# First tile by four row blocks, and pooling's projection first in the gates' stage with a new order on GpSimd

**Profile.** The page is one execution under the profiler, slowest core; times in us unless marked ns, Lnnn a source line. Parts: engine busy times, 40 slices in busy tenths (PEclk is TensorE's granted clock), DMA queues, the critical chain, the costliest instruction groups (busy, mean ns, idle before and its releaser), DMA issues.

```text
span 1896.7 us, 28253 instructions; the slowest of 8 cores (1893.6 to 1896.7 us)
## 1 busy us (share of the span) xinstructions
PE 1873.0 (99%) x9504; PEld 894.1 (47%) x9504; DVE 885.5 (47%) x1698; ACT 647.0 (34%) x1168; POOL 619.3 (33%) x784
## 2 busy tenths in 40 slices
PE   7999999999999999999999999999999999999998
PEld 4455444444445544444444554444444455444443
DVE  4454662355455555225635455423473555533225
ACT  4355143122435504222244551422223454141122
POOL 3347513122034751222104574222201466321220
PEclk9999999999999999999999999999999999999999
DMA  9652584475834357536773455645566334652432
GB/s 298 123 102 48 153 167 78 68 165 116 186 67 79 69 133 155 89 68 144 147 167 54 78 120 127 128 72 110 129 162 132 56 58 88 153 93 49 86 67 89
DMA packets 39882, 212.09 MB, mean 112 GB/s; under 512 B 4544, under 2 KB 4800, under 8 KB 23232
## 3 DMA queue, kind: packets, MB, share of 16 engines
q0 software_dynamic: 17856, 130.03, 40.1%
q1 hardware_dynamic: 21888, 80.25, 12.5%
HBM read 319.32 MB, written 17.83 MB: 178 GB/s over the span
## 4 chain that ended last, share of the span: by engine, by line
PE 96%; POOL 1%; DMA 1%; issue 1%; DVE 1%; ACT 0%; SPq 0%; DVEq 0%; POOLq 0%; ACTq 0%
PE ps L434 92%; PE ps L440 2%; PE ps L499 1%; PE ps L512 1%; PE ps L500 1%; DMA gx<-x 1%; POOL ptmp L1092 1%; PE ps L487 0%; PE ps L479 0%; DVE xn L823 0%; POOL pbf L1097 0%; POOL ptmp L1096 0%; ACT ring L705 0%; POOL stat L1071 0%; SPq L365 0%
## 5 line engine op out<-in xcount | busy, mean ns | idle before, releaser
L434 PE MATMUL ps<-ring,mem 128*128 128x512 bf16 x2048 | 446.3, 379 | 0.0
L434 PE MATMUL ps<-sgh,ring 128*128 128x512 bf16 x2048 | 445.3, 379 | 0.0
L434 PE MATMUL ps<-ring,hT 128*128 128x512 bf16 x1792 | 404.3, 381 | 2.6 <-DVE ring L887 1.9
L434 PE MATMUL ps<-hT,ring 128*128 128x512 bf16 x1536 | 364.4, 380 | 3.4 <-ACT ring L705 2.8
L434 PEld LDWEIGHTS ps<-sgh,ring 128*128 128x128 bf16 x2048 | 199.8, 98 | 238.0
L849 DVE TENSOR_TENSOR gx<-ps,gx 128x512 f32<-128x512 f32 x320 | 218.3, 689 | 199.5 <-PE ps L434 199.3
L434 PEld LDWEIGHTS ps<-ring,mem 128*128 128x128 bf16 x2048 | 199.5, 98 | 236.7
L769 ACT ACTIVATE scr<-ps 128x512 f32<-128x512 f32 x256 | 152.8, 597 | 461.2 <-PE ps L434 461.2
L434 PEld LDWEIGHTS ps<-ring,hT 128*128 128x128 bf16 x1792 | 174.0, 98 | 204.5 <-issue 6.4
L1025 DVE TENSOR_TENSOR mem<-scr 128x512 bf16<-128x512 f32 x128 | 88.6, 692 | 346.8 <-ACT scr L769 346.8
L1124 POOL DMA_DIRECT2D ring<-wall x121 | 69.2, 572 | 494.8 <-PE ps L434 477.0
(11 more groups left out here) (102 smaller groups left out, 1530.0 us busy)
## 6 DMA issues: line engine op xcount, KB each, us to landing
ring<-wall POOLq DMA_DIRECT2D x121, 1024.0 KB, 10.7
gx<-x SPq DMA_DIRECT2D x40, 512.0 KB, 7.0
out<-gx SPq DMA_DIRECT2D x31, 512.0 KB, 3.4
vzx<-xt SPq DMA_DIRECT2D x24, 512.0 KB, 6.7
pbf<-x SPq DMA_DIRECT2D x24, 512.0 KB, 11.1
mem<-wall SPq DMA_DIRECT2D x8, 512.0 KB, 14.8
gx<-wall SPq DMA_DIRECT2D x8, 512.0 KB, 13.1
pbf<-qtab SPq DMA_DIRECT2D x4, 1024.0 KB, 4.8
```

The source lines that it names most:

```text
L434: ins = pe.matmul(out, lhsT=lhsT, rhs=rhs, start=i == 0, stop=i == len(pairs) - 1)
```

**Starting point.**

| what | before |
|---|---|
| time, median of 3 runs | 1898.6 us (1898.31 to 1898.78) |
| profiled execution, its own time | 1898.25 us |
| its span, slowest of 8 cores | 1896.7 us (the cores: 1893.6 to 1896.7) |
| TensorE busy over the span | 1873.0 us, 99% |
| VectorE / ScalarE / GpSimd busy | 885.5 / 647.0 / 619.3 us |
| granted TensorE clock, mean over the cores | 0.997 to 0.999 |
| TensorE's longest waits | 8.3 us (first row block), 2.8 us, 1.9 us |
| granted clock, 20 to 30 us and 50 to 60 us | 0.78 and 0.83 |
| TensorE busy, 474 to 948 us | 473.68 of 474 us |
| GpSimd, pooling of half 0 in the first tile, groups 0, 1, 2 | 4.7, 5.8, 7.1 us (134.25 to 138.9, 140.93 to 146.72, 146.72 to 153.79) |

**Task.**

```python
D_MODEL, BATCH, SEQ, CHUNK = 1024, 8, 4096, 128
N_RET_HEADS, RET_QK_DIM, RET_V_DIM = 4, 128, 256
POOL_WINDOWS = (2, 4, 8, 16)   # 4 groups of 128 channels
D_FF = 4096
...
def multiscale_pool(u, w_grp, scale):
    cs = jnp.cumsum(uf, axis=1)
    for g, w in enumerate(POOL_WINDOWS):
        csg = cs[..., sl]
        shifted = jnp.pad(csg, ((0, 0), (w, 0), (0, 0)))[:, :S]
        cnt = jnp.minimum(t + 1, w).astype(jnp.float32)[None, :, None]
        outs.append((csg - shifted) / cnt - uf[..., sl])
    p = jnp.stack(outs, axis=2)
    y = jnp.einsum('bsgc,gcd->bsgd', p, w_grp.astype(jnp.float32)).reshape(B, S, POOL_W)
    return (y * scale.astype(jnp.float32)).astype(u.dtype)

def hybrid_layer(x, ...):
    h = rmsnorm(x, ln_mix)
    z = h @ w_in                       # q | k | v | g | pu | gate_logits
    ...
    ret = retention_chunkwise(qh, kh, vh)          # rotary q, k; chunks of 128; running state
    mu = jnp.mean(ret, axis=-1, keepdims=True)
    var = jnp.mean(jnp.square(ret - mu), axis=-1, keepdims=True)
    ret_n = ((ret - mu) * lax.rsqrt(var + EPS)).reshape(B, S, RET_V_W) * gn_gain
    y_ret = (jax.nn.silu(g) * ret_n) @ w_ret_up
    y_pool = multiscale_pool(pu, pool_w, pool_scale) @ w_pool_up
    gates = jax.nn.sigmoid(gate_logits + b_gate)
    mixed = gates[..., :D] * y_ret + gates[..., D:] * y_pool
    x = x + mixed @ w_o
    h2 = rmsnorm(x, ln_mlp)
    return x + jnp.square(jax.nn.relu(h2 @ w_up)) @ w_down

def reference(x, ...):
    return rmsnorm(hybrid_layer(x, ...), ln_final)
```

**Modification.** Six things are changed. (1) `GATE_ORDER` starts with pooling's projection of half 0, and that of half 1 is the fifth of ten instead of the sixth; the chunks of `pu` and of the first `ga` change places in the ring. (2) GpSimd's stream in the gates' stage has three pooling groups ahead of `group_rstd(s, 1)`, the fourth ahead of `group_rstd(s, 2)`, and the loads of chunks 11 to 14 at other places; in the first tile pooling waits for `s_pwb` first. (3) In the first tile the `g` groups run as four row blocks of the first chunk, four of the second, then the other four of each. (4) The transposes of row blocks 2 to 7 stand behind groups given in `FIRST_T`. (5) On ScalarE the squares of row blocks 4 to 7 stand behind the Silus of the second run, and the casts of chunks 1, 2 and 3 behind other Silus, the last of them ahead of the two last Silus instead of behind them; GpSimd casts chunk 1 after four roots instead of eight; VectorE scales blocks 2, 3 and 4 ahead of or between their evictions. (6) SyncE issues chunk 1's load after row block 3 instead of after row block 7.

```diff
--- before.py
+++ after.py
@@ -27,10 +27,21 @@
 GAM = [1.0 - 2.0 ** (-5.0 - h) for h in range(H)]
 
 
-C_G, C_Q, C_V0, C_K, C_V1, C_GA0, C_PU, C_GA1, C_RET0, C_POOL, C_RET1, C_WO = 0, 2, 3, 4, 5, 6, 7, 8, 11, 12, 13, 14
+C_G, C_Q, C_V0, C_K, C_V1, C_PU, C_GA0, C_GA1, C_RET0, C_POOL, C_RET1, C_WO = 0, 2, 3, 4, 5, 6, 7, 8, 11, 12, 13, 14
 C_UP = (16, 18, 22, 26)
 C_DN = (20, 24, 28, 30)
 FFN = (("up", 0), ("up", 1), ("dn", 0), ("up", 2), ("dn", 1), ("up", 3), ("dn", 2), ("dn", 3))
+
+
+def gate_groups(s):
+
+
+    runs = ((0, 0), (1, 0), (0, 4), (1, 4)) if s == 0 else ((0, 0), (0, 4), (1, 0), (1, 4))
+    return [(i, t0 + t) for i, t0 in runs for t in range(4)]
+
+
+
+FIRST_T = {(0, 1): (2, 3), (1, 1): (4,), (1, 2): (5,), (1, 3): (6,), (0, 4): (7,)}
 
 
 def retention_steps():
@@ -61,7 +72,7 @@
 
 def casts_until(c, engine):
     return sum(e == engine for row in CASTS[:c + 1] for e in row)
-GATE_ORDER = (("ga", 0, 0), ("ga", 0, 1), ("pu", 0, 0), ("ga", 1, 0), ("ga", 1, 1), ("pu", 0, 1),
+GATE_ORDER = (("pu", 0, 0), ("ga", 0, 0), ("ga", 0, 1), ("ga", 1, 0), ("pu", 0, 1), ("ga", 1, 1),
               ("ga", 2, 0), ("ga", 2, 1), ("ga", 3, 0), ("ga", 3, 1))
 
 
@@ -93,11 +104,10 @@
         little("n1", s, tb)
 
     for s in range(NT):
-        for i in range(2):
-            for tb in range(NTB):
-                if s == 0 and i == 0:
-                    n1(0, tb)
-                big("g", s, i, tb)
+        for i, tb in gate_groups(s):
+            if s == 0 and i == 0:
+                n1(0, tb)
+            big("g", s, i, tb)
         for tb in range(NTB):
             big("q", s, tb)
             big("v", s, 0, tb)
@@ -309,7 +319,7 @@
             if c < 2:
                 return ("g", s, c, 7)
             if c < 11:
-                return (("q", s, 7), ("v", s, 0, 7), ("k", s, 7), ("v", s, 1, 7), ("ga", s, 0, 1, 3), ("pu", s, 0, 1, 3),
+                return (("q", s, 7), ("v", s, 0, 7), ("k", s, 7), ("v", s, 1, 7), ("pu", s, 0, 1, 3), ("ga", s, 0, 1, 3),
                         ("ga", s, 1, 1, 3), ("ga", s, 2, 1, 3), ("ga", s, 3, 1, 3))[c - 2]
             if c < 16:
                 return (("ret", s, 1, 3), ("pool", s, 1, 7), ("ret", s, 1, 7), ("wo", s, 7, 0), ("wo", s, 7, 1))[c - 11]
@@ -370,8 +380,8 @@
                     sp.dma_start(out=cbt[:, 0:144].bitcast(F32), in_=id_d).then_inc(l_id, 16)
                 if tb == 1:
                     load_w32(0, 0, 1, 2, 3)
-            load_w32(1, 0, 1)
-            load_w32(1, 2, 3)
+                if tb == 3:
+                    load_w32(1, 0, 1, 2, 3)
 
             sp.wait_ge(s_xn1, 4)
             load_w32(2, 0, 1, 2, 3)
@@ -515,20 +525,20 @@
 
             pe.wait_ge(l_id, 16)
             for s in range(NT):
-                for i in range(2):
-                    if s > 0:
-                        w = weights(s, C_G + i)
-                    for tb in range(NTB):
-                        if s == 0 and i == 0:
-                            for b in (0, 1) if tb == 0 else (tb + 1,) if tb < NTB - 1 else ():
-                                norm1T(b)
-                                if b == 0:
-                                    idle_products()
-                        if s == 0 and tb == 0:
-                            w = weights(s, C_G + i)
-                        if i == 0:
-                            pe.wait_ge(*free("n1", s, tb))
-                        rows(w, tb, "g", s, i, tb)
+                if s == 0:
+                    norm1T(0)
+                    idle_products()
+                    norm1T(1)
+                wg = {}
+                for i, tb in gate_groups(s):
+                    if i not in wg:
+                        wg[i] = weights(s, C_G + i)
+                    if i == 0:
+                        pe.wait_ge(*free("n1", s, tb))
+                    rows(wg[i], tb, "g", s, i, tb)
+                    if s == 0:
+                        for b in FIRST_T.get((i, tb), ()):
+                            norm1T(b)
                 wq, wv0 = weights(s, C_Q), weights(s, C_V0)
                 if s == 0:
                     pe.wait_ge(l_cb, 16)
@@ -549,8 +559,8 @@
                     if kind == "pu":
                         wpu = wpu or weights(s, C_PU)
                         w = wpu
-                    elif half == 0:
-                        wg = weights(s, C_GA0 if i == 0 else C_GA1 + i - 1)
+                    else:
+                        wg = weights(s, C_GA0 if i == 0 else C_GA1 + i - 1) if half == 0 else wg
                         w = wg
                     for cb in range(4):
                         cols(w, cb, hT, half, kind, s, i, half, cb)
@@ -708,23 +718,25 @@
             act.activation(out=msqh, in_=epsc, func=AF.Square)
             for s in range(NT):
                 if s == 0:
-                    for tb in range(4):
-                        norm1_a(0, tb)
-                        if tb == 1:
-                            cast(0)
-                for i in range(2):
-                    for tb in range(NTB):
-                        if s == 0 and i == 0 and 1 <= tb <= 4:
-                            norm1_a(0, tb + 3)
-                        if s == 0 and i == 0 and tb == 7:
+                    norm1_a(0, 0)
+                    norm1_a(0, 1)
+                    cast(0)
+                    norm1_a(0, 2)
+                    norm1_a(0, 3)
+                for i, tb in gate_groups(s):
+                    act.wait_ge(*full("g", s, i, tb))
+                    act.activation(out=sg[:, tb, i * 512:(i + 1) * 512], in_=bank("g", s, i, tb)[:],
+                                   func=AF.Silu).then_inc(free("g", s, i, tb)[0], 1)
+                    if s == 0:
+                        if (i, tb) == (0, 3):
                             cast(1)
-                        if s == 0 and i == 1 and tb == 3:
+                        if i == 1 and tb < 4:
+                            norm1_a(0, tb + 4)
+                        if (i, tb) == (0, 7):
                             cast(2)
-                        act.wait_ge(*full("g", s, i, tb))
-                        act.activation(out=sg[:, tb, i * 512:(i + 1) * 512], in_=bank("g", s, i, tb)[:],
-                                       func=AF.Silu).then_inc(free("g", s, i, tb)[0], 1)
+                        if (i, tb) == (1, 5):
+                            cast(3)
                 if s == 0:
-                    cast(3)
                     act.wait_ge(l_cf, 16)
                     act.wait_ge(s_init, 5)
                 for tb in range(NTB):
@@ -968,10 +980,14 @@
                     cast(0, 4)
                     norm1_evict(1)
                     cast(0, 6)
-                    for tb in range(2, NTB):
+                    norm1_b(2)
+                    norm1_b(3)
+                    norm1_evict(2)
+                    norm1_evict(3)
+                    norm1_b(4)
+                    for tb in range(5, NTB):
                         norm1_b(tb)
-                        if tb >= 3:
-                            norm1_evict(tb - 1)
+                        norm1_evict(tb - 1)
                     norm1_evict(NTB - 1)
                 if s == 0:
                     dve.wait_ge(l_cf, 16)
@@ -1133,7 +1149,8 @@
             pool.wait_ge(s_init, 2)
             for tb in range(NTB):
                 norm1_rstd(0, tb)
-            cast(1)
+                if tb == 3:
+                    cast(1)
             cast(2)
             cast(3)
             load(0, 4)
@@ -1147,23 +1164,26 @@
                     rotary_k(s, tb)
                 load(s, 9, 10)
                 group_rstd(s, 0)
-                group_rstd(s, 1)
-                load(s, 11)
+                if s == 0:
+
+                    pool.wait_ge(s_pwb, 1)
                 pooling(s, 0, 0)
-                group_rstd(s, 2)
                 pooling(s, 0, 1)
                 pooling(s, 0, 2)
+                group_rstd(s, 1)
+                pooling(s, 0, 3)
+                group_rstd(s, 2)
                 group_rstd(s, 3)
-                pooling(s, 0, 3)
-                load(s, 12, 13)
-                group_rstd(s, 4)
+                load(s, 11)
                 pooling(s, 1, 0)
                 pooling(s, 1, 1)
+                group_rstd(s, 4)
+                load(s, 12, 13)
+                pooling(s, 1, 2)
                 group_rstd(s, 5)
-                pooling(s, 1, 2)
+                pooling(s, 1, 3)
                 load(s, 14)
                 group_rstd(s, 6)
-                pooling(s, 1, 3)
                 group_rstd(s, 7)
                 load(s, 15)
                 for half in range(2):
@@ -1247,7 +1267,7 @@
 
 
     wall = np.empty((NCH, 128, 4096), dtype=np.float32)
-    for c, j in enumerate((4, 5, 0, 2, 1, 3, 7, 6, 8, 9, 10)):
+    for c, j in enumerate((4, 5, 0, 2, 1, 3, 6, 7, 8, 9, 10)):
         wall[c] = win(j)
     wall[C_RET0] = rows8(w_ret_up[0][:, 0:512])
     wall[C_POOL] = np.ascontiguousarray(w_pool_up[0].reshape(4, 128, 1024).transpose(1, 0, 2)).reshape(128, 4096)
```

**After the run.** Slower: a run takes 1.2% more time than it did.

| what | before | after |
|---|---|---|
| time, median | 1898.6 us | 1914.95 us |
| profiled execution, its own time / span | 1898.25 / 1896.7 us | 1914.69 / 1913.2 us |
| TensorE busy | 1873.0 us | 1874.3 us |
| TensorE's granted clock, mean of each core | 0.997 to 0.999 | 0.995 to 0.997 |
| start of the first group of the gates' stage, tile 1 | 114.12 us | 116.25 us |

The change makes the kernel slower: the ratio is 1.0116, with a 95% interval of 1.0092 to 1.014. Of the five executions after the change, one took 2268.43 us with one die at a clock of 0.82 to 0.83 and is left out, and one took 1938.89 us with two cores at 0.98, which is in the interval but not in what follows. The other three took 1914.42 to 1914.95 us, so I reckon with the difference of the medians, 16.35 us (0.86%). The two spans differ by 16.5 us.

A forecast was written before the change was run, and what follows sets the result against it. The prediction took TensorE to set the time, waiting only about 16 us over the span. It added 10.6 us of gates' stage waits and about 1 us in the first tile to 1898.6: 1910 us, range 1899 to 1917.

The forecast's parts named there:

- The cause: Gates' stage, second tile: the second retention block's root, behind three pooling groups, ends at 603.1 us instead of 596.
- the length of the waits: Gates' stage: TensorE waits about 2.1 us in each of tiles two to four, about 4.3 us in tile one.
- the granted clock: Behind the gates' stage waits: a dip could add a few us; not included in the sum.
- its other branch, 1894 us: Whole kernel: second root in time, gates' stage costs nothing, first tile gains 2.8 us and the slow clock; no chance given.
- the first tile: First tile: early fourth-chunk cast removes 2.8 us; chunk 1's casts add about 2, blocks 4 and 6 some 2 and 1.3; net +1.
- The other side: Gates' stage: gaps between GpSimd's groups close, pooling starts earlier, the second root is in time; 1894 us, no chance given.

**Why the prediction was wrong: the right cause and the right waits, but the clock behind them left out of the sum.**

**The cause.** The forecast was 1910 us (1899 to 1917), 11.4 us more than before. The kernel got slower by 16.35 us, from 1898.6 to 1914.95 us, because GpSimd computes three pooling groups before the root of the second retention block. ScalarE's normalization waits for that root, VectorE's swish for the normalization, and the swish frees the PSUM banks which TensorE needs for the third block's output. With the second and third root moved ahead of pooling groups 2 and 3, and everything else of the change kept, the kernel took 1900.98 us, so 14.0 of the 16.35 us are this. In the trace they are 10.3 us of waiting and 4.2 us of matmuls at half the clock behind it, less 0.6 us for a wait that is gone. The other 2.2 us are the rest of the change; the trace puts them in the first tile, whose gates' stage starts 2.1 us later.

**Right: the length of the waits.** The forecast added up the chain from durations of the trace before: three pooling groups 15.5 us, root 1.9, normalization 1.9, half a swish 0.65, against the time at which TensorE came for the banks. It gave 2.1 us in tiles two to four and 4.3 us in the first tile. Measured: 2.18, 1.94, 1.95 and 4.20 us, in all 10.3 us against 10.6. (The forecast lets TensorE come for the banks at 603.5 us; its row has 603.69, and with that its own chain, which ends at 605.8, gives the 2.1 us that it states.) It worked because the groups were taken from start to start. Group 0 of the half takes 3.86 us from its first start (593.92) to the next group's (597.78), while its three operations last 1.06, 1.04 and 1.27 us, 3.37 in all. The Trainium skill ("Perfetto Trace Analysis", section "GPSIMD Engine Instruction") advises the same, to time GpSimd by the spacing of starts and not by the reported durations; this trace agrees, with 0.5 to 0.7 us between the two in each of the three groups.

**Wrong: the granted clock was named but not priced.** This is the step that failed. The forecast said that a dip of the clock behind the waits could add a few us, and put nothing for it into the sum, though its other branch, 1894 us, counts "the slow clock behind" the 2.8 us wait. It was there to be read: in the trace before, the 2.81 us wait ahead of the first `q` group was followed by eight matmuls in 3.28 us instead of 1.73. After the change the 4.20 us wait was followed by 2.5 us of loss at 1.2 GHz, and the 2.18 us wait by 1.7 us; the two waits of 1.9 us were followed by none. With matmuls of no use in the four waits the clock behind the first two stayed at 1.00 and the kernel took 1911.33 us, 3.6 us less, though the chain was no shorter. A sum with waits and clock gives 14 us for the gates' stage. With the gates' stage part of the change alone, on the kernel before, the kernel took 1911.96 us, 13.2 us over before; there the slowest core lost 1.5 us and not 2.5 behind the wait of 4.2 us.

**Wrong by about a microsecond: the first tile.** The forecast took off the 2.8 us wait for the last casts, added 2 + 2 + 1.3 us for the four-row-block order, and called the sum +1; its own terms give 2.5. The gates' stage of the first tile began 2.1 us later. That the terms come so near is luck, as two larger amounts stand behind it. With the three casts of the fourth chunk moved ahead of ScalarE's two last Silus, and nothing else changed, the kernel before took 1893.97 us: 4.8 us less, not 2.8, since the slow matmuls behind the wait (1.7 us) went too. The four-row-block order cost about 7 us, by the difference between that time and the 1900.98 us of the changed kernel with its roots moved ahead. TensorE's waits between the first `g` group and `q`, that of `q` included, grew from 4.2 to 9.0 us, although 2.8 us of the 4.2 went: 2.1 us for the second chunk's casts, now needed after four groups instead of eight; 2.1 and 1.6 us for scaled row blocks 4 and 6 (counted from 0), whose squares now stand behind Silus; 1.5 us for block 3, 0.5 us for an eviction, 0.4 us for block 2, and 0.9 us for the fourth chunk's casts, whose load was issued at 45.1 instead of 32.9 us because it waits until the last row block is scaled. The granted clock gave a part of that back: over 16 to 60 us it was 0.96 on the slowest core, before 0.88.

**The other side** of the forecast, a root that is in time and 1894 us, did not come about: the second block's root in the second tile ended at 611.09 us. The forecast has 603.1 us, and the stage had by then been shifted by 8.2 us, so it was as late as forecast.

The two parts measured apart, 13.2 us and 2.2 us, lack 0.9 us of the 16.35 us of the whole. The 1.0 us that the slowest core of the profile lost less behind the first tile's wait is of that size, and this loss differs from core to core: 1.4 to 2.8 us behind the same 4.2 us over the 16 cores of the two profiles.

What is not settled: why equal waits cost the cores unequal amounts, which no run changed. How the 7 us of the four-row-block order split among its waits is read from the trace only; none of them was taken away alone.

**What to carry to other kernels.**

When small operations that gate another engine share one in-order stream with long ones, find for each small one the time at which its last consumer needs the result, and put it before whatever would run past that time; here 1.9 us of roots behind 15 us of pooling cost 14 us, and moving two calls brought it back. Price a new wait of TensorE as the wait plus the slow matmuls behind it, read from waits of like length in the same trace and on all its cores, and give it as a range: here it was 1.4 to 2.8 us behind 4.2 us, mostly 1.7 behind 2.2, and next to nothing behind 1.9. And measure a bundle of changes apart: one of these, three casts moved ahead of two Silus, was a gain of 4.8 us that the others buried.

**What the hardware showed that was not expected.**

- Waits of nearly one length were followed by different clocks. On the slowest core the clock was 0.79 over the 8 us behind a wait of 2.18 us, and 1.00 behind waits of 1.94 and 1.95 us. TensorE had been busy without a gap for 117 to 131 us up to each of them.
- All eight cores of that profile say the same, with exceptions. Behind 2.18 to 2.20 us seven lost 1.7 us and one, after 2.18 us, nothing. Behind 1.93 to 1.95 us, twice on each core, 14 of 16 lost nothing and two 0.2 us. In the profile before, behind 2.81 us in the first tile, two of seven cores lost nothing and five 1.6 to 1.7 us. So the length of the wait alone does not settle it, and no bound is drawn here.
- Matmuls of no use made the kernel faster: 46 of them, placed in waits, brought 3.6 us.
- With the engine busy on all eight cores for 1.9 ms, the granted clock was 0.995 to 0.997 in the mean of each core over the profiled execution after the change, and matmuls of 512 columns came every 216 ns.
